# Three chained transformer blocks on one core: set-up and first operands of the second block's attention inside its projection, the convolution's layer norm inside the first head's steps

## What was changed

In `block2_project`, GpSimd now fills the constants, places ones and head 0's logit rows, and copies head 0's high q; SyncE transfers head 0's logit rows and head 0's q and k into the finished tiles 4 and 5 of the mixer tile. In `block2_mix` that work is gone for head 0, and the transfers are reordered. `ln_mean` takes four products of the tile itself in place of two of summed pairs, the second of them after head 0's first four chunks. `ln_square`, `ln_variance`, `ln_root` and `ln_scale` go into head 0's steps, the gate ahead of head 1's. Head 1's operands are split after head 0's last chunk, and all 12 chunks of head 1 stand in step 0 of head 0; for later heads they stay where they were.

```diff
 block2_project
+            sp.wait_ge(u_ready, 2)
+            for x, landed in enumerate((q_landed, k_landed)):
+                sp.wait_ge(drained, unit_at[5 + 2 * x, 0, 1])
+                for y in (0, 64):
+                    sp.dma_start(M[y:y + 64, 4 + x, :], M[0:64, 8 + 4 * x, :]).then_inc(landed, 16)
+                sp.wait_ge(landed, 32)
...
+            pool.wait_ge(F1.s["sums_done"], 1)
+            then(pool.memset(c.logit_rows, 1.0))
+            then(pool.memset(c.max_in, 1.0))
+            for e in range(2):
+                then(pool.memset(c.values[e][:, :, 64 - 64 * e:128 - 64 * e], 1.0))
...
+            pool.wait_ge(logits_landed, 32)
+            then(pool.tensor_copy(c.PWR[64:68, 3, :], c.logit_rows))
+            pool.wait_ge(q_landed, 32)
+            pool.tensor_copy(c.PWR[0:64, 2, :], M[0:64, 4, :]).then_inc(operands, 1)
 block2_mix
+    raw_of = lambda h: c.X[:, 6 - 2 * (h % 2):8 - 2 * (h % 2), :] if h else M[:, 4:6, :]
+    def chunks_at(h, t):
+        if h == 1:
+            return range(12) if t == 0 else ()
+        return range(2 * t, 2 * t + 2) if t < 4 else range(4 + t, 5 + t) if t < 8 else ()
 sync
-            operands(0)
             operands(1)
-            sp.dma_start(c.W[:, 0, :], c.inp["w_pw_2"]).then_inc(pw_landed, 16)
-            logits(0)
             logits(1)
+            operands(2)
             maxima(0, 0)
             maxima(0, 1)
-            operands(2)
+            sp.dma_start(c.W[:, 0, :], c.inp["w_pw_2"]).then_inc(pw_landed, 16)
 tensor
             def ln_mean(n):
-                pe.wait_ge(sums_dve, n + 1)
-                pe.matmul(PS[:, 7 - n, :], c.ones_h[:, :], sums[2 * n], start=True, stop=False)
-                pe.wait_ge(sums_pool, n + 1)
-                pe.matmul(PS[:, 7 - n, :], c.ones_h[:, :], sums[2 * n + 1], start=False, stop=True).then_inc(mean_done, 1)
+                for k in range(4):
+                    mm = pe.matmul(PS[:, 7 - n, :], c.ones_h[:, :], M[:, k, halves[n]], start=k == 0, stop=k == 3)
+                mm.then_inc(mean_done, 1)
...
             ln_mean(0)
-            ln_mean(1)
             for x in range(4):
                 scores(0, x)
+            ln_mean(1)
             turn(0, 0)
-            ln_variance(0)
             for x in range(4, 12):
                 scores(0, x)
-            ln_variance(1)
             turn(0, 1)
...
+                    if h == 0:
+                        if 1 <= t < 5:
+                            ln_variance(0, t - 1)
+                        elif 6 <= t < 10:
+                            ln_variance(1, t - 6)
 scalar
+            operand(0, 0)
+            operand(0, 1)
             act.preload_act_table_set("natural_log_exp_and_others")
+            maxima(0, 0)
+            operand(1, 0)
+            operand(1, 1)
+            maxima(0, 1)
             for h in range(8):
+                if h == 1:
+                    for k in range(4):
+                        gate(k)
+                    act.preload_act_table_set("natural_log_exp_and_others")
                 for t in range(12):
                     exps(12 * h + t)
+                    if h == 0:
+                        if t < 4:
+                            ln_square(0, t)
+                        elif 5 <= t < 9:
+                            ln_square(1, t - 5)
+                        if t == 5:
+                            ln_root(0)
+                        if t == 10:
+                            ln_root(1)
 vector
             operand(0, 0)
             operand(0, 1)
-            ln_centre(0)
-            operand(1, 0)
-            operand(1, 1)
             for x in range(4):
                 maximum(0, x)
-            ln_centre(1)
+            ln_centre(0)
             maxima_low(0, 0)
             for x in range(4, 12):
                 maximum(0, x)
             join(0)
-            ln_scale(0)
-            ln_scale(1)
+            operand(1, 0)
+            operand(1, 1)
             maxima_low(0, 1)
+            ln_centre(1)
...
+                    if h == 0 and t in (7, 11):
+                        ln_scale(t // 4 - 1)
```

More of the change, by code:

```diff
@@ L112, in __init__ @@
         self.row_par = sb("row_params", [P, 4])
+        self.logit_rows, self.max_in = self.rows[64:68, 0:T], self.rows[96:100, 0:T]
+        self.values = [self.norm_tiles[1][:, e, :].rearrange("p (t n) -> p t n", n=P) for e in range(2)]
+        self.mean_of = [self.masks[:, 4 + e, :] for e in range(2)]
+        self.upper = self.small[:, 40:41]
         self.ones_h = sb("ones_half", [P, P])
@@ L1907, in block2_project @@
     with c.stage("products", "drained", "split_hi", "split_ready", "u_ready", "taps", "row_step", "padded", "spilled_0",
-                 "spilled_1", *names) as (
-            block, products, drained, split_hi, split_ready, u_ready, taps, row_step, padded, spilled_0, spilled_1, *sems):
+                 "spilled_1", "set_up", "q_landed", "k_landed", "logits_landed", "operands", *names) as (
+            block, products, drained, split_hi, split_ready, u_ready, taps, row_step, padded, spilled_0, spilled_1, set_up, q_landed,
+            k_landed, logits_landed, operands, *sems):
         ns = dict(zip(names, sems))
@@ L1935, in _ @@
                     c.load_pair(sp, slot[i], tiles(i)[0], "w_v_2", i - 9)
+                if i == 9:
+                    sp.wait_ge(row_step, 7)
+                    sp.wait_ge(set_up, 1)
+                    for x in range(2):
+                        sp.dma_start(c.logit_rows[x:x + 1, :], c.rows[32 * x:32 * x + 1, 0:T]).then_inc(logits_landed, 16)
+            sp.wait_ge(u_ready, 2)
[4 more added lines that the diff above has]
+                sp.wait_ge(landed, 32)
         @block.gpsimd
@@ L1941, in _, with then @@
             F1.pairs(pool)
+            done = 0
+            def then(ins):
+                nonlocal done
+                done += 1
+                ins.then_inc(set_up, 1)
+                pool.wait_ge(set_up, done)
+            pool.wait_ge(F1.s["sums_done"], 1)
[3 more added lines that the diff above has]
+                then(pool.memset(c.values[e][:, :, 64 - 64 * e:128 - 64 * e], 1.0))
+                own, other = slice(64 * e, 64 * e + 64), slice(64 - 64 * e, 128 - 64 * e)
+                then(pool.memset(c.mean_of[e][:, other], 0.0))
+                then(pool.memset(c.mean_of[e][own, own], 1.0 / 64))
+                then(pool.memset(c.mean_of[e][other, own], RMS_EPS / 64))
+                then(pool.memset(c.upper[64 * e:64 * e + 64, :], float(e)))
+            pool.wait_ge(row_step, 7)
+            then(pool.tensor_copy(c.PWR[64:68, 2, :], c.max_in))
+            pool.wait_ge(u_ready, 3)
+            then(pool.tensor_copy(c.hidR[64:68, 6, :], c.max_in))
+            pool.wait_ge(logits_landed, 32)
+            then(pool.tensor_copy(c.PWR[64:68, 3, :], c.logit_rows))
+            pool.wait_ge(q_landed, 32)
+            pool.tensor_copy(c.PWR[0:64, 2, :], M[0:64, 4, :]).then_inc(operands, 1)
         @block.tensor
@@ L2143, in block2_mix @@
     sets = [c.PWR[:, 0:4, :], c.hidR[:, 4:8, :], c.XR[:, 0:4, :]]
-    raw = [c.X[:, 4 + 2 * b:6 + 2 * b, :] for b in range(2)]
-    below, upper = c.PWR[:, 8, :], S[:, 40:41]
-    logit_rows, max_in = c.rows[64:68, 0:T], c.rows[96:100, 0:T]
+    raw_of = lambda h: c.X[:, 6 - 2 * (h % 2):8 - 2 * (h % 2), :] if h else M[:, 4:6, :]
+    below = c.PWR[:, 8, :]
+    logit_rows, max_in = c.logit_rows, c.max_in
     spare = c.norm_tiles[1]
-    values = [spare[:, e, :].rearrange("p (t n) -> p t n", n=P) for e in range(2)]
+    values = c.values
     half_tile = lambda tile, n: tile[:, halves[n]]
@@ L2153, in block2_mix @@
     mask_rows, mask_cols, ident = [c.tables_r[:, x, :] for x in range(3)]
[L2154 to L2160, removed]
+    max_rows = [c.masks[0:4, 2 * b:2 * b + 2, :].bitcast(F32R) for b in range(2)]
+    mean_of = c.mean_of
+    ln_sq = [half_tile(H[:, at, :], n) for at in (2, 3) for n in range(2)]
     ln_rstd = [half_tile(c.PW[:, 6, :], n) for n in range(2)]
@@ L2177, in max_columns @@
         return S[:, at:at + 4]
+    def chunks_at(h, t):
+        if h == 1:
+            return range(12) if t == 0 else ()
+        return range(2 * t, 2 * t + 2) if t < 4 else range(4 + t, 5 + t) if t < 8 else ()
     row_items = [("scores", 0, x) for x in range(4)] + [("turn", 0, 0)] + [("scores", 0, x) for x in range(4, 12)] + [("turn", 0, 1)]
-    for h in range(1, 8):
-        row_items += [("scores", h, x) for x in range(10)] + [("turn", h, 0)] + [("scores", h, x) for x in range(10, 12)]
-        row_items += [("turn", h, 1)]
+    for h in range(7):
+        for t in range(12):
+            if t == 6:
+                row_items += [("turn", h + 1, 0)]
+            row_items += [("scores", h + 1, x) for x in chunks_at(h, t)]
+            if t == 9:
+                row_items += [("turn", h + 1, 1)]
     row_at = {what: i for i, what in enumerate(row_items)}
@@ L2209, in block2_mix @@
     var_at = counted([what for what in misc if what[0] == "var"])
```

(134 more changed lines are left out.)

## What the kernel has to compute

```python
def second_block(x, ...):                       # S = 1024, 8 heads of 64, CONV_WIDTH_2 = 512
    proj = rmsnorm(x, norm_mix_g) @ w_in
    q, k, v, ga, gb, f_logit = jnp.split(proj, SPLITS, axis=-1)
    log_f = jax.nn.log_sigmoid(f_logit + b_forget)
    attn = fox_attention(q, k, v, log_f)        # softmax(q.k/8 + c_t - c_s), causal; c = cumsum(log_f)
    attn = headwise_rmsnorm(attn, attn_out_g, 8)
    u = causal_depthwise_conv(ga * jax.nn.sigmoid(gb), conv_dw_w, conv_dw_b)     # 31 taps
    u = jax.nn.silu(layernorm(u, conv_ln_g, conv_ln_b))
    conv = headwise_rmsnorm(u @ w_conv_pw + b_conv_pw, conv_out_g, 8)
    x = x + jnp.concatenate([attn, conv], axis=-1) @ w_out
    ...
```

## The kernel as it stood

| What | Value |
|---|---|
| time, median of 3 runs (lowest to highest) | 3933.1 us (3932.15 to 3934.73) |
| profiled execution: own time, span | 3933.87 us, 3931.8 us |
| whole span: PE, DVE, ACT, POOL busy; granted clock | 94%, 57%, 31%, 7%; 0.971 |
| 1360 to 1570 us (projection): PE, DVE, POOL busy; clock | 200.64, 190.40, 1.21 us of 210; 0.97 |
| 1570 to 1599 us: PE, DVE, POOL busy; clock | 15.90, 14.30, 15.26 us of 29; 0.80 |
| 1599 to 1628 us: PE, DVE, ACT busy; clock | 19.54, 14.78, 13.44 us of 29; 0.79 |
| 1648 to 1676 us (head 1's steps): PE, DVE, ACT busy; clock | 28.00, 12.44, 12.32 us of 28; 1.00 |
| last tap of the convolution (DVE) | ends at 1573.4 us |
| chunks 0 to 3 of head 0's scores, to the transpose | 1599.2 to 1603.6 us |
| first `ln_variance` (4 products) on PE | 1603.8 to 1608.8 us |
| chunks 4 to 11 of head 0's scores, maxima of them | 1608.8 to 1615.8 us |
| one operand of a head: ACT copy, DVE difference | 1.15 and 1.04 us, 1.21 and 1.21 us |

### Profiler output for the unedited kernel

The page is one execution under the profiler, slowest core; times in us unless marked ns, Lnnn a source line. Parts: engine busy times, 40 slices in busy tenths (PEclk is TensorE's granted clock), DMA queues, the critical chain, the costliest instruction groups (busy, mean ns, idle before and its releaser), DMA issues. The chain is left out here.

```text
span 3931.8 us, 43749 instructions
## 1 busy us (share of the span) xinstructions
PE 3703.8 (94%) x17498; PEld 3017.8 (77%) x17498; DVE 2225.6 (57%) x3018; ACT 1228.3 (31%) x1790; POOL 257.8 (7%) x184
## 2 busy tenths in 40 slices
PE   7988799999999799799999999998999979999997
PEld 6887677888888588566788888876987758888885
DVE  1077657777776599444446554545455574444445
ACT  1143343222222531444332222325323363223223
POOL 3310000000001300210000000022000000000000
PEclk9999899999999899899999999999999999999998
DMA  3110001111111110212023223211131201111111
GB/s 109 53 65 0 22 33 43 49 49 49 49 49 49 65 49 33 65 33 86 33 97 101 92 86 107 86 59 55 50 70 57 81 11 54 43 65 43 43 54 54
DMA packets 67963, 225.14 MB, mean 57 GB/s; under 512 B 5517, under 2 KB 18189, under 8 KB 62402
## 3 DMA queue, kind: packets, MB, share of 16 engines
q1 hardware_dynamic: 67202, 221.86, 16.4%
q10 hardware_dynamic: 576, 0.72, 0.1%
HBM read 200.34 MB, written 13.70 MB: 54 GB/s over the span
## 5 line engine op out<-in xcount | busy, mean ns | idle before, releaser
L1158 PE MATMUL psum<-mixer_r,pairs_r 128*128 128x512 f32 x2016 | 795.7, 395 | 32.7 <-DVE gemm_input_r L1563 20.2
L1159 PE MATMUL psum<-gemm_input_r,pairs_r 128*128 128x512 f32 x2016 | 788.3, 391 | 0.0
L1160 PE MATMUL psum<-mixer_r,pairs_r 128*128 128x512 f32 x2016 | 788.1, 391 | 0.0
L1196 PE MATMUL psum<-hidden_r,pairs_r 128*128 128x512 f32 x1216 | 478.0, 393 | 11.3 <-DVE residual L1627 6.1
L1158 PEld LDWEIGHTS psum<-mixer_r,pairs_r 128*128 128x128 f32 x2016 | 380.7, 189 | 122.8 <-DVE pairs_r L1558 22.0
L1197 PE MATMUL psum<-hidden_r,pairs_r 128*128 128x512 f32 x1216 | 474.6, 390 | 0.0
L1198 PE MATMUL psum<-hidden_r,pairs_r 128*128 128x512 f32 x1216 | 474.6, 390 | 0.0
L1633 DVE TENSOR_TENSOR residual<-residual,psum 128x512 f32<-128x512 f32 x560 | 362.2, 684 | 166.8 <-PE psum L1198 139.8
L1159 PEld LDWEIGHTS psum<-gemm_input_r,pairs_r 128*128 128x128 f32 x2016 | 381.2, 189 | 81.2 <-issue 3.1
L1160 PEld LDWEIGHTS psum<-mixer_r,pairs_r 128*128 128x128 f32 x2016 | 380.8, 189 | 80.0
L1569 DVE TENSOR_TENSOR pairs_r<-pairs,pairs_r 128x2048 fp32r<-128x2048 f32 (+1 forms) x108 | 223.6, 2072 | 278.6 <-ACT pairs_r L1333 278.6
(11 more groups left out here) (529 smaller groups left out, 6058.1 us busy)
## 6 DMA issues: line engine op xcount, KB each, us to landing
pairs<-in_w_up SPq DMA_DIRECT2D x38, 1024.0 KB, 7.1
pairs<-in_w SPq DMA_DIRECT2D x32, 1024.0 KB, 5.3
pairs<-in_w_down SPq DMA_DIRECT2D x16, 1024.0 KB, 5.2
norm_a<-in_w_ada SPq DMA_DIRECT2D x12, 1024.0 KB, 5.2
norm_b<-in_w_ada SPq DMA_DIRECT2D x12, 1024.0 KB, 5.2
pairs<-in_w_down SPq DMA_DIRECT2D x22, 512.0 KB, 3.3
weight_slots<-in_w_in SPq DMA_DIRECT2D x10, 1024.0 KB, 4.7
pairs<-in_w_in SPq DMA_DIRECT2D x10, 1024.0 KB, 5.2
```

Source lines behind the costliest of these rows:

```text
L1158: pe.matmul(out, w_hi[:, at], c.MR[:, k, halves[n]], start=k == 0, stop=False)
L1159: pe.matmul(out, w_hi[:, at], c.HR[:, k, halves[n]], start=False, stop=False)
L1160: mm = pe.matmul(out, w_lo[:, at], c.MR[:, k, halves[n]], start=False, stop=k == KT - 1)
L1196: pe.matmul(bank, hi, hid(0, ch, n, kd), start=kd == 0, stop=False)
```

## A guess before measuring

TensorE was taken to bound the kernel, with mixing busy without a gap from head 1's steps on. Head 1 beginning 16 us earlier, less about 4.5 us for the gate, gave net 11 to 12 us: 3921.5 us, between 3914 and 3929.

## Measured

Run time stayed within half a per cent, down by 0.38%.

| | before | after |
|---|---|---|
| median of 6 runs each | 3933.08 us | 3917.3 us (3914.91 to 3922.91) |
| ratio after to before, 95% interval | | 0.9962 (0.9952 to 0.9973) |
| profiled execution: own time, span, clock | 3933.87, 3931.8 us, 0.971 | 3916.74, 3914.7 us, 0.973 |

The kernel is 15.8 us faster by the medians. `chunks_at(h, t)` is called with the head whose steps run and gives the chunks of head h + 1, so `h == 1` puts the twelve chunks of head 2 into step 0 of head 1, which TensorE reaches while ScalarE does the gate; head 1's chunks keep their places in head 0's steps.

The account below looks back on a forecast made before the run.

Parts of the forecast that it names:

- Scores 14.5 us earlier: Start of mixing: head 0's operands no longer wait for transfer or GpSimd, so scores start near 1584.5 us, 14.5 us earlier.
- The chunks of head 0 end near 1600 us, not 1615.8: Head 0's first scores: the second mean (about 4 us) replaces the first variance ahead of chunk 4; chunks end near 1600.
- VectorE splits head 1, ... and reduces twelve chunks in one go, while head 0's first output waits behind them: it comes near 1614: Before head 0's first output: split 2.4 us, centring 2.5, twelve chunks 9 to 10; output near 1614, 14 us earlier.
- The steps up to head 1 lose ten chunks (9 us) and gain eight products (7 us), 15.5 us: Head 0's steps, 17.4 us before: ten chunks leave, eight variance products come; head 1 begins near 1629.5, 16 us earlier.
- The gate costs 4.5 us: Between head 0's and head 1's exponentials: gate takes 7.25 us on ScalarE, TensorE has some 3 queued; about 4.5 lost.
- The projection's own end doesn't move: End of the projection: it shouldn't move, as VectorE ends 6 us before TensorE there.
- the rival: GpSimd's work delays VectorE's taps over 6 us, gate and bunched maxima fully exposed at clock 0.8: near 3942 us; slower 0.05.

## Review

### Why the prediction came out, and where its steps failed

The prediction gave 3921.5 us, 3914 to 3929; measured were 3917.3 and, in a second set of runs, 3917.5 us, against 3933.1 and 3931.2. Direction and size held, but three steps inside the sum did not, and that the total came out is in part luck, as their misses offset each other: head 0's first output came 13.6 us sooner than forecast, while its steps took 8.3 us more and the gate 3.2 us more.

The main cause of the gain: the constants, head 0's logit rows, q and k are ready when the projection ends, so TensorE starts head 0's scores 4.4 us after the projection's last product instead of 19.6. With this half alone (squares, variances, roots, scaling and gate of the norm put back ahead of head 0's steps, the means left in four products) the stage up to head 2 takes 80.1 us instead of 90.4, which is 10.3 of the whole change's 13.4 us; with the moved norm alone, the means in four products again, it takes 88.7, and the time does not move (3930.1 us against 3930.0). The halves together give 1.4 us more than their sum of 12.0; as the new means stand in both, the split is not exact.

- **Scores 14.5 us earlier:** right, 15.2 us. The first mean ran beside the copies and differences of head 0's operands, as said, and ended 0.15 us after them (1583.82 against 1583.66 us).
- **The chunks of head 0 end near 1600 us, not 1615.8:** sooner, 1596.0. The first four chunks took 2.29 us at a clock of 1.00, where they had taken 3.57 at 0.50; the forecast had no term for the clock there.
- **"VectorE splits head 1, ... and reduces twelve chunks in one go, while head 0's first output waits behind them: it comes near 1614":** wrong, and the step that failed first. The twelve chunks are head 2's and stand in head 1's step 0; head 0's first output came at 1600.4 us, 27.4 us earlier, counted from the projection's end.
- **The steps up to head 1 lose ten chunks (9 us) and gain eight products (7 us), 15.5 us:** wrong by the same misreading. No chunk left them; with the eight products they took 23.8 us instead of 17.4. Head 1 still began 21.1 us earlier where 16 was forecast.
- **The gate costs 4.5 us:** mis-sized. Head 1's steps grew by 7.7 us, from 24.6 to 32.3. With neither the gate nor the bunch (head 2's twelve chunks in one step) they took 25.3 us; with the gate and the chunks spread 32.8; with the bunch and no gate 32.1. So the gate alone costs 7.5 us. The forecast counted on 3 us of queued work under its 7.25 us, and that was there (3.2 us); but the gate began only when the last exponential of head 0 had ended, 1.4 us after head 1's first weights, and TensorE stood idle for 6.2 us and ran at a clock of 0.50 for 3.3 us behind. The bunch filled that hole and cost as much: TensorE waited 1.63 us for the first of VectorE's maxima, which stood behind the norm's scaling, and then had a clock of 0.51 for 8 us. Of the 7.0 us that gate and bunch cost together, 5.4 are the same products running longer and 1.6 idle time.
- **The projection's own end doesn't move:** right (1579.43 against 1579.60 us). But half of the rival, that GpSimd's set-up holds up the convolution's taps on VectorE, is real, see the next lines; its other half, an exposed gate, came too: 7.5 us where the sum had 4.5, as the line above says.

The hold-up is seen in the two rows of the taps (line, operation, count: shortest/median/longest ns), before and after:

```profile
L2082 DVE SCALAR_TENSOR_TENSOR mixer<-scratch,params,mixer x120: 1277/1285/1287, 1387.4 to 1572.1; 128x1024 f32<-128x1024 f32 x120
```

```profile
L2125 DVE SCALAR_TENSOR_TENSOR mixer<-scratch,params,mixer x120: 1277/1285/2073, 1386.1 to 1573.6; 128x1024 f32<-128x1024 f32 x120
```

The 120 taps took 156.9 us instead of 154.2. Those 2.7 us went into the 6 us by which VectorE had ended before TensorE (its last tap now ends at 1574.9 us), so nothing of them reached the end.

The profiled spans differ by 17.1 us, 3.7 more than the stage. No run shows where that rest lies; executions of one kernel lie further apart than that (before, on one chip: 3925.3 to 3934.1 us), and the second set of runs shows 13.7 us.

### What to carry to other kernels

Look first at what the first instruction of a stage waits for; what needs only earlier results can be set up in the shadow of a stage bounded by another engine, and most of that gain stays (15.2 us at the start, 10.3 at the end here). Work moved off a prologue into busy steps is paid there again: 15 us won at the first output were worth 1.7 us two heads later. Pulling work forward into a hole on one engine hides nothing if that work then waits for a third engine and runs at a lower clock: here the hole cost 7.5 us open and 7.0 us filled. And before costing a helper such as `chunks_at`, read its calls, not its name.

### What the runs showed of the hardware

A tap on VectorE with two SBUF inputs takes 1285 ns by itself and took up to 2073 ns in the kernel after: the eight taps from 1488.44 us on, beside two GpSimd copies, took 11.85 us where eight took 10.53 before, and the copies 1.77 and 1.92 us where the same form elsewhere took 1.03:

```profile
1488.44 11.85 DVE L2125 SCALAR_TENSOR_TENSOR mixer<-scratch,params,mixer 128x1024 f32<-128x1024 f32 x8
```

```profile
1488.85 1.77 POOL L1978 CAST pairs_r<-rows 4x1024 fp32r<-4x1024 f32 x1 [119.02 <-DVE rows L2162]
1490.68 1.92 POOL L1980 CAST hidden_r<-rows 4x1024 fp32r<-4x1024 f32 x1
```

The rest of the 2.7 us stands in the two other stretches of taps beside a copy: 25.71 us for nineteen against 25.05 before, and 20.57 for fifteen against 19.78.

The Trainium skill, GPSIMD Engine Reference, section 1. Specifications, row SBUF interfaces, says that GpSimd shares them with VectorE, with contention where a VectorE instruction has two SBUF inputs or is in a 2-port mode; the trace agrees, with 2.7 us over the whole convolution.

A switch of ScalarE's table cost 1.28 us and little more: the load began 0.02 us after the last exponential's end (1625.50 us), and the first Silu 1.30 us after the load's start, so 1.32 us lie between them. The Trainium skill, ScalarE: Activation LUTs, What ACT_TABLE_LOAD costs, gives about 1283 ns for the load, which agrees, and a further drain of about 1380 ns, which these rows do not show; the measurement decides: two loads and four activations made 7.25 us.

TensorE's granted clock in the stretch of the gate was 0.72, a mean of its two levels (1.2 and 2.4 GHz): 1.00 until 1630.33 us, and 0.51, the lower level, from there to 1638.36 us, although TensorE was busy for 7.64 of these 8.03 us. What went before was one idle stretch of 1.63 us, until 1628.95 us, and 1.4 us of products at 1.00. With the gate and spread chunks TensorE had stood idle for 6.19 us, and the clock was 0.50 in the 3.3 us behind. In the same place without gate and bunch, where it stood idle for 0.48 us in all of head 1's steps, it stayed at 1.00, the upper level.
